# The last FFN chunk in column order, with its down weights in a memory of their own and all last products on VectorE

**Profiler page.** How to read it: one execution, slowest core, us unless ns; L and a number is a source line. 1 busy time by engine, 2 the same in 40 slices (tenths; PEclk the granted TensorE clock), 3 DMA queues, 4 the chain that set the end, 5 groups by cost and what they waited for, 6 DMA issues and landing times.

```text
span 3311.9 us, 62729 instructions; the slowest of 8 cores (3309.7 to 3311.9 us)
## 1 busy us (share of the span) xinstructions
PE 3273.2 (99%) x21644; PEld 2079.7 (63%) x21644; DVE 1865.7 (56%) x4077; ACT 724.1 (22%) x1358; POOL 451.2 (14%) x529
## 2 busy tenths in 40 slices
PE   8999999999999999999999999999999999999997
PEld 6666666666666666666666666666666666666665
DVE  7777677756677666443454445344757444444345
ACT  4222313223222323111211112111221211121113
POOL 0001300002200022000200011000221200020001
PEclk9999999999999999999999999999999999999999
DMA  8765688774677643444444444444344444445443
GB/s 184 147 107 83 119 146 134 125 115 71 117 132 121 107 81 60 77 85 71 69 73 75 67 70 77 72 75 72 64 77 73 71 74 74 68 95 104 74 74 80
DMA packets 197024, 302.90 MB, mean 91 GB/s; under 512 B 97520, under 2 KB 134000, under 8 KB 196720
## 3 DMA queue, kind: packets, MB, share of 16 engines
q0 software_dynamic: 62640, 227.08, 43.5%
q1 hardware_dynamic: 132448, 69.58, 8.4%
q10 hardware_dynamic: 1632, 2.23, 0.3%
HBM read 497.92 MB, written 30.06 MB: 159 GB/s over the span
## 4 chain that ended last, share of the span: by engine, by line
PE 94%; DVE 2%; POOL 1%; DMA 1%; issue 1%; ACT 1%; SPq 0%; DVEq 0%; ACTq 0%; POOLq 0%
PE ps L785 63%; PE ps L824 27%; PE ps L959 2%; DVE sb_xn L1340 1%; POOL sb_rstd L688 1%; DMA sb_x<-xT 1%; PE ps L914 0%; PE ps L910 0%; DVE sb_x L1327 0%; PE ps L892 0%; PE ps L774 0%; SPq L640 0%; DMA w_ys<-sb_U 0%; DVE sb_hid L1370 0%; DVE sb_x L1382 0%
## 5 line engine op out<-in xcount | busy, mean ns | idle before, releaser
L785 PE MATMUL ps<-sb_xn,sb_wbf 128*128 128x408 bf16 (+1 forms) x14208 | 2209.5, 317 | 1.0 <-DVE sb_ze L1586 0.5
L785 PEld LDWEIGHTS ps<-sb_xn,sb_wbf 128*128 128x128 bf16 x14208 | 1383.4, 98 | 790.8 <-issue 3.2
L1370 DVE TENSOR_TENSOR sb_hid<-ps,sb_tmp 128x408 bf16<-128x408 f32 (+1 forms) x768 | 409.6, 535 | 1147.8 <-PE ps L785 1015.7
L824 PE MATMUL ps<-sb_hid,sb_wbf 128*128 128x408 bf16 (+1 forms) x6144 | 958.3, 317 | 8.6 <-DVE sb_hid L1370 5.6
L1382 DVE SCALAR_TENSOR_TENSOR sb_x<-ps,sb_x 128x408 f32<-128x408 f32 (+1 forms) x1536 | 765.2, 532 | 139.4 <-PE ps L824 87.1
L1121 ACT ACTIVATE sb_tmp<-ps 128x408 f32<-128x408 f32 (+1 forms) x768 | 359.9, 473 | 2126.9 <-PE ps L785 2118.3
L824 PEld LDWEIGHTS ps<-sb_hid,sb_wbf 128*128 128x128 bf16 x6144 | 600.2, 98 | 355.8 <-issue 16.4
L659 POOL DMA_DIRECT2D sb_wbf<-wpc x432 | 232.5, 540 | 2753.1 <-PE ps L785 1901.5
L688 POOL TENSOR_TENSOR sb_rstd<-sb_rstd,sb_sq 128x1088 f32<-128x1088 f32 x72 | 180.0, 2500 | 50.7 <-ACT sb_sq L1040 44.1
L1340 DVE SCALAR_TENSOR_TENSOR sb_xn<-sb_x,sb_small,sb_rstd 128x408 bf16<-128x408 f32 (+1 forms) x264 | 143.7, 590 | 0.0
L1040 ACT ACTIVATE sb_sq<-sb_x 128x1088 f32<-128x1088 f32 x84 | 92.7, 1108 | 97.6 <-POOL sb_rstd L688 54.5
(11 more groups left out here) (175 smaller groups left out, 900.5 us busy)
## 6 DMA issues: line engine op xcount, KB each, us to landing
sb_wbf<-wpc POOLq DMA_DIRECT2D x432, 512.0 KB, 7.1
sb_cs<-w_cs SPq DMA_DIRECT2D x20, 408.0 KB, 6.3
sb_x<-xT SPq DMA_DIRECT2D x8, 544.0 KB, 16.4
w_xs<-sb_xn SPq DMA_DIRECT2D x16, 272.0 KB, 6.8
sb_U<-w_xs SPq DMA_DIRECT2D x128, 34.0 KB, 4.4
sb_xn<-w_ys SPq DMA_DIRECT2D x128, 34.0 KB, 6.3
yT<-sb_x SPq DMA_DIRECT2D x8, 544.0 KB, 8.9
sb_mc<-w_mc SPq DMA_DIRECT2D x20, 216.0 KB, 5.8
```

The source lines that it names most:

```text
L785: mm = T.matmul(self.bank(g)[:, 0:nsz], w[:, k, :], self.xn[:, h, k, n0:n0 + nsz], start=(k == 0), stop=(k == KT - 1))
L824: mm = T.matmul(self.bank(g)[:, 0:nsz], wv[kk // 2][:, kk % 2, m * 128:(m + 1) * 128], self.hid[:, kk, n0:n0 + nsz], start=(kk == 0), stop ...
L1370: V.tensor_tensor(self.hid[:, j, n0:n0 + nsz], self.bank(self.g[("up", f, c, h, j, n)])[:, 0:nsz], self.tmp[u % 4][:, 0:nsz], ALU.mult).th ...
```

**Timings so far.**

| | before |
|---|---|
| time, median of 3 | 3312.99 us |
| profiled execution's own time | 3312.92 us |
| its span (slowest core) | 3311.9 us |
| PE busy | 3273.2 us, 99% |
| DVE busy | 1865.7 us, 56% |
| ACT busy | 724.1 us, 22% |
| POOL busy | 451.2 us, 14% |
| chain that ended last: PE | 94% |
| chain that ended last: DVE | 2% |

**Computes.**

```python
def _rmsnorm(x, g):
    xf = x.astype(jnp.float32)
    y = xf * lax.rsqrt(jnp.mean(xf * xf, axis=-1, keepdims=True) + EPS) * g.astype(jnp.float32)
    return y.astype(x.dtype)

def _ffn_half(x, g, w_gu, w_down):
    h = _rmsnorm(x, g)
    gate, up = jnp.split(h @ w_gu, 2, axis=-1)
    return (jax.nn.silu(gate) * up) @ w_down
...
            x = x + 0.5 * _ffn_half(x, norm_g[i, 2], ffn_w_gate_up[i, 1], ffn_w_down[i, 1])
        y = _rmsnorm(x, final_norm_g)
```

**Patch.** In the last chunk everything, gate and up too, goes by column piece in the order `LASTSEQ`: an entry (j, n) is gate and up of weight piece j on column piece n, an entry (None, n) the eight down products of column piece n. The two down weight pieces are loaded into buffers of their own, placed where the convolution had its working memory, and wait for no ring buffer. The sums of squares of column pieces 0 and 1 stand between gate and up, or behind up, of later pieces; the reciprocal roots of these pieces stand between Silus. All 24 products with root and gain are VectorE's, some of them between the products of hidden channels. For column piece 2 the down products of four tiles begin with three of their four hidden pieces before the fourth is ready (`LASTSPLIT`).

```diff
@@ -24,6 +24,10 @@
 DOWN = [(0, 0), (0, 1), (1, 0), (1, 1), (0, 2), (1, 2)] + [(m, n) for m in range(2, KT) for n in range(3)]
 LAST = (3, 7, 1)
 LASTDOWN = [(m, n) for n in range(3) for m in range(KT)]
+
+LASTSEQ = [(0, 0), (1, 0), (2, 0), (3, 0), (0, 1), (None, 0), (1, 1), (2, 1), (3, 1), (0, 2), (None, 1),
+           (1, 2), (2, 2), (3, 2), (None, 2)]
+LASTSPLIT = 4
 NPAIR = 32
 NBLK = 11
...
 
-        self.lastsq = at("sb_lastsq", [128, KT, HC], F32R, offset=off)
+        o[0] = off
+        self.lastsq = place("sb_lastsq", [128, 2, KT, 408], F32R)
+        self.wlast = []
+        for i in range(2):
+            self.wlast.append(place("sb_wlast%d" % i, [128, 2048], BF16))
...
@@ -517,12 +542,7 @@
                     E.dma_start(out=yh[:, ct, :], in_=self.x[:, h, ct, :]).then_inc(self.st_out, 16)
         for n, (n0, nsz) in enumerate(PC):
             for ct in range(0, KT, 2):
-                if n == 0 and ct < 6:
-                    E.wait_ge(self.p_y, ct + 2)
-                elif n == 0:
-                    E.wait_ge(self.d_norm, 24 * self.ni[(6, 1)] + 2)
-                else:
-                    E.wait_ge(self.d_norm, 24 * self.ni[(6, 1)] + 2 + 8 * (n - 1) + ct + 2)
+                E.wait_ge(self.d_norm, 24 * self.ni[(6, 1)] + 8 * n + ct + 2)
                 E.dma_start(out=yh[:, ct:ct + 2, n0:n0 + nsz], in_=self.x[:, 1, ct:ct + 2, n0:n0 + nsz]).then_inc(self.st_out, 16)
         E.wait_ge(self.st_out, 16 * (6 + KT + 12))
...
@@ -654,9 +674,13 @@
             if p == 1:
                 for i in range(2, 12):
                     G.wait_ge(self.ld_xa[i], 16)
-            if p >= NWBF:
+            if NWBF <= p < n - 2:
                 G.wait_ge(self.pe_grp, self.piece_end[p - NWBF])
-            G.dma_start(out=self.wbf[p % NWBF][:, :], in_=self.d_wpc[self.piece_src[p]]).then_inc(self.ld_w[p % NWBF], 16)
+            if p >= n - 2:
+                i = p - (n - 2)
+                G.dma_start(out=self.wlast[i][:, :], in_=self.d_wpc[self.piece_src[p]]).then_inc(self.ld_wl[i], 16)
+            else:
+                G.dma_start(out=self.wbf[p % NWBF][:, :], in_=self.d_wpc[self.piece_src[p]]).then_inc(self.ld_w[p % NWBF], 16)
             if p == NWBF - 1:
                 for nm in ("re", "im"):
                     G.dma_start(out=self.bp[nm][:], in_=self.i_bp[nm]).then_inc(self.ld_bp, 16)
@@ -666,17 +690,6 @@
         for q in range(n - NWBF + 1, n + 1):
             for k, m in self.adds_at.get(q, ()):
                 self.pool_add(k, m)
-        self.pool_last()
-
-    def pool_last(self):
-
-        G = self.nc.gpsimd
-        n0, nsz = PC[0]
-        G.wait_ge(self.a_rs, 3 * self.ni[(6, 1)] + 1)
-        for ct in range(6):
-            G.wait_ge(self.a_y, ct + 1)
-            G.tensor_tensor(self.x[:, 1, ct, n0:n0 + nsz], self.x[:, 1, ct, n0:n0 + nsz], self.rstd[:, n0:n0 + nsz],
-                            ALU.mult).then_inc(self.p_y, 1)
 
     def pool_add(self, k, m):
 
...
@@ -753,12 +766,12 @@
     def pe_last(self, n):
 
         T = self.nc.tensor
-        n0, nsz = PC[n]
+        nsz = PC[n][1]
         g = self.bg[("norm", 6, 1, n)]
         self.bopen(g)
         for m in range(KT):
             T.wait_ge(self.a_sqt, 8 * n + m + 1)
-            mm = T.matmul(self.bbank(g)[:, 0:nsz], self.onesr[:], self.lastsq[:, m, n0:n0 + nsz],
+            mm = T.matmul(self.bbank(g)[:, 0:nsz], self.onesr[:], self.lastsq[:, n % 2, m, 0:nsz],
                           start=(m == 0), stop=(m == KT - 1))
         mm.then_inc(self.pe_bg, 1)
 
...
 
+    def pe_ffn_last(self):
+
+        T = self.nc.tensor
+        f, c, h = LAST
+        for s, (j, n) in enumerate(LASTSEQ):
+            if j is None:
+                self.pe_down_last(n)
+                continue
+            P = self.piece[("gu", f, c, h, j)]
+            if n == 0:
+                self.wait_piece(P)
+            wv = self.wbf[P % NWBF][:, :].rearrange("p (h k c) -> p h k c", h=2, k=KT)
+            self.pe_acc(self.g[("gate", f, c, h, j, n)], wv[:, 0], h, n)
+            if (j, n) == (1, 1):
+                self.pe_last(0)
+            self.pe_acc(self.g[("up", f, c, h, j, n)], wv[:, 1], h, n)
+            if (j, n) == (1, 2):
+                self.pe_last(1)
+        self.pe_last(2)
+
+    def pe_down_last(self, n):
+
+        T = self.nc.tensor
+        f, c, h = LAST
+        n0, nsz = PC[n]
+        wv = [w[:, :].rearrange("p (k c) -> p k c", k=2) for w in self.wlast]
+        if n == 0:
+            for i in range(2):
+                T.wait_ge(self.ld_wl[i], 16)
+        split = LASTSPLIT if n == 2 else 0
+        T.wait_ge(self.d_t, self.tu[("hid", f, c, h, 2 if split else 3, n)] + 1)
+        for m in range(split):
+            g = self.g[("down", f, c, h, m, n)]
+            self.open(g)
+            for kk in range(3):
+                T.matmul(self.bank(g)[:, 0:nsz], wv[kk // 2][:, kk % 2, m * 128:(m + 1) * 128],
+                         self.hid[:, kk, n0:n0 + nsz], start=(kk == 0), stop=False)
+        if split:
+            T.wait_ge(self.d_t, self.tu[("hid", f, c, h, 3, n)] + 1)
+        for m in range(KT):
+            g = self.g[("down", f, c, h, m, n)]
+            if m >= split:
+                self.open(g)
+            for kk in range(3 if m < split else 0, 4):
+                mm = T.matmul(self.bank(g)[:, 0:nsz], wv[kk // 2][:, kk % 2, m * 128:(m + 1) * 128],
+                              self.hid[:, kk, n0:n0 + nsz], start=(kk == 0), stop=(kk == 3))
+            mm.then_inc(self.pe_grp, 1)
+
     def pe_ffn(self, f, c, h):
+        if (f, c, h) == LAST:
+            return self.pe_ffn_last()
         T = self.nc.tensor
         start = (f, c, h) == (0, 0, 0)
...
@@ -1039,40 +1097,31 @@
             dst = self.sq[m % 2]
         A.activation(dst[:, :], self.x[:, h, m, :], AF.Square).then_inc(self.a_sq, 1)
 
-    def act_last(self):
+    def act_ffn_last(self):
+
 
         A = self.nc.scalar
-        A.activation(self.warm[:], self.halfpi[:], AF.Ln)
-        for m in range(KT):
-            self.act_last_square(0, m)
-        for m in range(KT):
-            self.act_last_square(1, m)
-        self.act_last_rstd(0)
-        for m in range(4):
-            self.act_last_square(2, m)
-            if m < 2:
-                self.act_last_gain(m)
-        self.act_last_rstd(1)
-        for m in range(4, KT):
-            self.act_last_square(2, m)
-            if m < 6:
-                self.act_last_gain(m - 2)
+        f, c, h = LAST
+        for j, n in LASTSEQ:
+            if j is None:
+                if n == 2:
+                    A.activation(self.warm[:], self.halfpi[:], AF.Ln)
+                for m in range(KT):
+                    self.act_last_square(n, m)
+                continue
+            self.act_silu(f, c, h, j, n)
+            if (j, n) == (1, 1):
+                self.act_last_rstd(0)
+            if (j, n) == (1, 2):
+                self.act_last_rstd(1)
         self.act_last_rstd(2)
-        for m in range(4, 6):
-            self.act_last_gain(m)
 
     def act_last_square(self, n, m):
 
         A = self.nc.scalar
         n0, nsz = PC[n]
         A.wait_ge(self.d_x, self.xv(3, 7, 1, m, n))
-        A.activation(self.lastsq[:, m, n0:n0 + nsz], self.x[:, 1, m, n0:n0 + nsz], AF.Square).then_inc(self.a_sqt, 1)
-
-    def act_last_gain(self, m):
-
-        A = self.nc.scalar
-        A.activation(self.x[:, 1, m, 0:PC[0][1]], self.x[:, 1, m, 0:PC[0][1]], AF.Copy,
-                     scale=self.gvec[:, 6, m:m + 1]).then_inc(self.a_y, 1)
+        A.activation(self.lastsq[:, n % 2, m, 0:nsz], self.x[:, 1, m, n0:n0 + nsz], AF.Square).then_inc(self.a_sqt, 1)
 
     def act_last_rstd(self, n):
         A = self.nc.scalar
...
@@ -1280,10 +1335,6 @@
         for h in range(NH):
             for c in range(8):
                 self.dve_ffn(3, c, h)
-        for ct in range(KT):
-            self.dve_last(1, ct)
-        for ct in range(KT):
-            self.dve_last(2, ct)
 
     def dve_start(self, n):
 
...
@@ -1356,34 +1407,64 @@
         elif kind == "states":
             self.dve_states(s)
 
+    def dve_hid(self, f, c, h, j, n):
+
+        V = self.nc.vector
+        n0, nsz = PC[n]
+        u = self.tu[("hid", f, c, h, j, n)]
+        V.wait_ge(self.a_t, u + 1)
+        V.wait_ge(self.pe_grp, self.done("up", f, c, h, j, n))
+        V.tensor_tensor(self.hid[:, j, n0:n0 + nsz], self.bank(self.g[("up", f, c, h, j, n)])[:, 0:nsz],
+                        self.tmp[u % 4][:, 0:nsz], ALU.mult).then_inc(self.d_t, 1)
+
+    def dve_add(self, f, c, h, m, n):
+
+        V = self.nc.vector
+        n0, nsz = PC[n]
+        V.wait_ge(self.pe_grp, self.done("down", f, c, h, m, n))
+        if c > 0:
+            V.wait_ge(self.d_x, self.xv(f, c - 1, h, m, n))
+        V.scalar_tensor_tensor(self.x[:, h, m, n0:n0 + nsz], self.bank(self.g[("down", f, c, h, m, n)])[:, 0:nsz],
+                               0.5, self.x[:, h, m, n0:n0 + nsz], ALU.mult, ALU.add).then_inc(self.d_x, 1)
+
```

(76 more changed lines are left out.)

**Predicted.** TensorE was taken to bound almost the whole span, a store backlog its end. Last root at 3296.2 us, 3.9 us of products and 3.6 us of landing gave 3303.7 us, or 3304.8 us timed; range 3302.0 to 3309.0 us.

**After the run.** New time over old: 0.9973, so close to no change.

The changed kernel took 3303.5 to 3304.7 us, against 3312.6 to 3313.8 us before: a ratio of 0.9973, with a 95% interval of 0.9962 to 0.9983, or about 9 us less. Half of its ten runs showed a clearly lower granted clock on one die or both and took over 5% longer; such runs are left out of every comparison here. The profiled execution took 3304.16 us.

A forecast was written before the change was run, and what follows sets the result against it.

The forecast's parts named there:

- The end was a backlog of stores, not VectorE alone: Last 20 us of the span: DMA engines full from 3300.3 to about 3310.8 us, so stores queue up behind the products.
- VectorE would end about 4 us sooner: VectorE's last product: forecast near 3300.1 us, against 3304.1 us before.
- the eight products: VectorE's products of column piece 2 after the last reciprocal root: eight of 490 ns, 3.9 us.
- The last root would come at 3296.2 us, as before: Last reciprocal root of the norm, after the last adds and squares: expected unchanged at about 3296.2 us.
- the table change: Risk on ScalarE: it must change tables back to Silu twice, which can eat some of the gain; no size given.
- The last landing: After VectorE's last product only the last store's landing follows: 3.6 us, taken from last issue to end before the change.
- Four stores would remain after the last matmul: Work left after TensorE's last matmul: four stores, besides adds, squares, norm and products.
- The weights as the way to slower: Last chunk's fourth weight piece, load issued only at 3245.2 us: if TensorE stood 10 us, 3314.8 us; slower 0.04.
- the fourth piece: The last chunk's fourth weight piece, wanted about three times sooner after the chunk's start.
- wait of TensorE's banks for the adds: Risk in the last chunk: TensorE's banks wait for the adds, eating some of the gain; no size given.

**Why the prediction was right.**

The main cause is that fourteen of the sixteen products of the first two column pieces and seven of their eight stores, 2.9 MB of the 4.46 MB stored at the end, now run under matmuls of later pieces instead of behind the last norm. With the new order kept and all products put after the last add, the kernel took 3312.1 to 3313.8 us, as before the change; with the products where the change has them it took 3303.5 to 3304.7 us. The end of the span came 8.9 us sooner: VectorE's last product 3.6 us, and the time from there to the end 5.3 us less.

- **The end was a backlog of stores, not VectorE alone: right.** Before, the end came 7.8 us after VectorE's last product, and the DMA engines were full until about 3310.4 us, 1.5 us before it (the forecast read 3310.8 us). With the four stores of the first column piece left out, VectorE ended at the same time, the end came 3.8 us after it, and the time fell by 4 us to about 3309 us. After the change it is 2.5 us.
- **VectorE would end about 4 us sooner: right, but partly by luck.** It was forecast at 3300.1 us and measured at 3300.50 us. Eight products remain behind the last root instead of thirteen. Two terms of that sum were off and nearly cancel: the root came 0.8 us later than forecast (next point), and the eight products, put at eight times 490 ns or 3.9 us, took 3.39 us. Their records overlap, so a sum of mean durations is too long; the same group had 3.4 us of busy time before the change.
- **The last root would come at 3296.2 us, as before: it came at 3297.0 us on the slowest core, and at 51.9 instead of 51.7 us from the chunk's start on the median core.** That sum was nearly right, but not its reason. TensorE ends its down products 1.6 us later (49.0 against 47.4 us), mostly because it pauses 1.37 us: a table load of 1.28 us stands behind ScalarE's wait for the sum of squares, and root, VectorE's products and the hidden product follow it. With the load put ahead of that wait the pause was gone and the root came 1.3 us sooner. On the other side, VectorE's two products ahead of the last adds are no longer slowed by GpSimd's, and ScalarE no longer computes gains between its squares: with only the products moved to VectorE, in the old order, the last add ended 0.7 us sooner, the last square followed it 1.0 us more closely, and the last root came 1.7 us sooner (50.0 against 51.7 us). The two sides nearly cancel; the prediction named the table change as a risk, gave it no term in the sum, and saw neither size.
- **The last landing was put at 3.6 us after VectorE's last product, as long as from the last issue to the end in the kernel before: too long.** That 3.6 us still held part of the backlog, for the DMA engines were full for 2.1 us after that issue. After the change the end comes 2.1 us after the last issue (3303.0 - 3300.94) and 2.5 us after VectorE. This makes up for the later root, so the span came out 0.7 us below the 3303.7 us that were summed.
- **Four stores would remain after the last matmul: there are five.** The last store of the second column piece waits for its last two products. The DMA view shows it done, at 3298.8 us, before the last four fill the engines, so it cost nothing that is seen.
- **The weights as the way to slower: small.** TensorE waited 0.39 us for the down weights on the slowest core, and not for the fourth piece; in the run with the late products it was 1.25 us. The wait shows on one or two of the eight cores, but the slowest one sets the time. No wait of TensorE's banks for the adds, the other risk named, shows on that core.
- **The move of the products to VectorE was not needed.** Alone, in the old order, it brought 3.9 us (3309.07 us); put back to GpSimd in the new order, it cost nothing (3303.5 to 3304.7 us in seven of eight runs).

The down weights' own buffers could not be tried apart: in the new order the second down piece is needed before the ring buffer that it would take is free, since that buffer's gate and up weights are used again for later column pieces. So their memory is a condition of the order; that is read from the code, not measured. What beginning four down tiles with three of their hidden pieces (`LASTSPLIT`) brings was not tried apart either.

**What to carry to other kernels.**

Count the time from the last computation to the end, and look whether the DMA engines are full in it; if so, the cure is to finish parts of the output earlier, not a faster last computation. Order the last stage so that whole pieces of the output are done while the bottleneck engine still works on others, and expect two cures of one backlog not to add up. When a function that needs another table is moved between others, put a tiny use of it ahead of the wait, so that the load is over when the data comes; here that brought the last root 1.3 us forward. And add up a row of overlapping products by the busy time of their group, not by count times mean: here 3.4 us against 3.9 us.

**What the runs showed of the hardware.**

GpSimd slowed VectorE more than it relieved it. In the kernel before, VectorE's products of 408 columns took 1083 ns in the mean: of the six that began while a GpSimd product ran, one took 1.16 us and five 1.42 to 1.44 us; the four that began while GpSimd was idle took 0.63 us. With four stores left out the mean was the same (1084 ns), and without GpSimd it was 634 ns in the old order and 638 ns in the new. So the ten products with GpSimd at work kept VectorE busy for 10.2 us, sixteen without it in the old order for 9.0 us, and six products on two other engines saved it nothing. The other way, GpSimd's product took 1.04 to 1.39 us beside those of VectorE. Put back to GpSimd in the new order, the six products ran beside VectorE's hidden products and adds, which read one input from PSUM: they took 1.04 us each, and VectorE's eight adds, three of them beside GpSimd, took 5.41 us, as without it. The Trainium skill, "SBUF — State Buffer", section "Who interferes with whom", says that a VectorE instruction with two inputs in SBUF contends with a GpSimd instruction that reads SBUF; these runs agree.

A table load appears right behind the wait for its data, not ahead of it: 1.75 us of idle time, then 1.28 us of load, then the Ln at 3286.51 us. The Trainium skill, "ScalarE: Activation LUTs", section "What ACT_TABLE_LOAD costs", gives 1283 ns for the load, as here, and 1380 ns of drain beside it. In the changed kernel no such drain is seen, as the load at 3287.67 us begins 0.02 us after the Exp before it and the Silu follows at 3288.97 us; by these rows a change of table costs 1.28 us.
